# The last four forget-gate projections as 512-column products, a later latent spread, and two smaller moves, in a two-layer decoder trunk

## The edit

Four things are done. The last four forget-gate tiles become `wide`: ScalarE copies the second half of the bank, VectorE adds it to the first half and scales the sum. ScalarE's copies stand between its softmax and cast work, so that its casts of chunk 7 (`front(7)`, `back(7)`) come after the copies of the second and the third of these tiles. The products that spread the latent's factor move from the middle of an indexer tile to its end, and VectorE's `back(2)` moves ahead of the scaling that needs them. The low part of the back of an FFN1's first chunk moves from VectorE to GpSimd. The first 8 of the idle products between the first transposes are left out.

```diff
# GpSimd
                 power(l * 3)
+                split_back(l, 0)
# ScalarE
+                def last_tile_low(t):
+                    act.wait_ge(feat_mm, l * NFEAT + (FX + 5 + t))
+                    act.wait_ge(tsum_out, l * NWIDE + (5 + t))
+                    nc.scalar.copy(tlo[t], ps[:, FILLB + (FX + t) % 2, S:2 * S]).then_inc(last_low, 1)
                 for p in range(NPAIR + 2):
                     if p >= 2:
                         out_high(p - 2)
+                    if p == 0:
+                        last_tile_low(0)
                     if p < NPAIR:
                         probs(2 * p)
                         probs(2 * p + 1)
                     if p == 0:
-                        act.wait_ge(feat_mm, l * NFEAT + (FX + 5))
+                        last_tile_low(1)
                         front(7)
-                        act.wait_ge(feat_mm, l * NFEAT + (FX + 6))
+                        last_tile_low(2)
                         back(7)
                     if p == 1:
-                        act.wait_ge(feat_mm, l * NFEAT + NFEAT)
+                        last_tile_low(3)
                         front(8)
                         back(8)
# TensorE
-                    if n == 0:
-                        idle((8, 2)[b])
+                    if n == 0 and b == NB - 1:
+                        idle(2)
+                def last_tile(t, s, at):
+                    if t < 2:
+                        pe.wait_ge(tsum_out, l * NWIDE + (NWIDE - 1 + t))
+                    else:
+                        pe.wait_ge(last_sum, l * 4 + (t - 1))
+                    for k in range(KT):
+                        u = wide(FILLB + (FX + t) % 2, w(s, at + k * P, P), k)
+                    u.then_inc(feat_mm, 1)
-                tile(QI + 2, back(1), FRONT, latent_rows)
+                tile(QI + 2, back(1), FRONT)
+                latent_rows()
                 logits(0)
-                tile(FX + 4, front(5), UNIT, bank=FILLB)
-                tile(FX + 5, back(5), FRONT, bank=FILLB)
+                last_tile(0, front(5), UNIT)
+                last_tile(1, back(5), FRONT)
                 logits(1)
-                tile(FX + 6, front(6, 0), 0, bank=FILLB)
+                last_tile(2, front(6, 0), 0)
                 turn(0)
-                tile(FX + 7, front(6), UNIT, bank=FILLB)
+                last_tile(3, front(6), UNIT)
                 turn(1)
# VectorE
-                if g == G_FFN1:
-                    split_back(l, 0)
+                    if (f, phase) == (0, 0):
+                        dve.wait_ge(w_back, chunk(l, 0) + 1)
-                def tile_out(j, bank=GU):
-                    dve.wait_ge(feat_mm, l * NFEAT + j + 1)
-                    nc.vector.tensor_tensor(feat[:, j, :], ps[:, bank + j % 2, 0:S], rows[:, :], ALU.mult
-                                            ).then_inc(feat_out, 1)
+                def last_tile_out(t):
+                    dve.wait_ge(scaled_out, l * NWIDE + (5 + t))
+                    dve.wait_ge(last_low, l * 4 + (t + 1))
+                    nc.vector.tensor_tensor(tsum[t], ps[:, FILLB + (FX + t) % 2, 0:S], tlo[t], ALU.add
+                                            ).then_inc(last_sum, 1)
+                    dve.wait_ge(last_sum, l * 4 + (t + 1))
+                    nc.vector.tensor_tensor(feat[:, FX + 4 + t, :], tsum[t], rows[:, :], ALU.mult).then_inc(feat_out, 1)
                 front(2, (1,))
+                back(2)
                 dve.wait_ge(crows_mm, l + 1)
                 nc.vector.tensor_tensor(cn, ct, ps[:, CB, 0:S], ALU.mult).then_inc(cn_out, 1)
-                back(2)
                     if p == 0:
-                        tile_out(FX + 4, FILLB)
+                        last_tile_out(0)
                         front(7)
-                        tile_out(FX + 5, FILLB)
+                        last_tile_out(1)
                     if p == 1:
                         back(7)
-                        tile_out(FX + 6, FILLB)
+                        last_tile_out(2)
                         turned(0)
-                        tile_out(FX + 7, FILLB)
+                        last_tile_out(3)
                         turned(1)
```

More of the change, by code:

```diff
@@ L214, in trunk @@
         tlo_out, tsum_out, scaled_out = sems("tlo_out tsum_out scaled_out")
+        last_low, last_sum = sems("last_low last_sum")
         part_out, xg_out, fin_act = sems("part_out")[0], sems("xg_out0 xg_out1"), sems("fin_act")[0]
@@ L305, in split_front, with split_back @@
                                         ALU.subtract).then_inc(w_front, 1)
-            def split_back(l, m):
-                k = NF + m
+            def split_back(l, k):
                 s, at = k % 2, slice(FRONT, CHUNK)
-                pool.wait_ge(w_back, chunk(l, k))
+                if chunk(l, k):
+                    pool.wait_ge(w_back, chunk(l, k))
                 pool.wait_ge(hi_back, chunk(l, k) + 1)
@@ L357, in _ @@
                 scale(l, 1, 2)
-                split_back(l, 4)
+                split_back(l, NF + 4)
                 scale(l, 2, 3)
@@ L828, in tile @@
                         pe.wait_ge(qi_out, l * NQI + (j - 2))
[L829 to L832, removed]
                     for k in range(KT):
```

## What the kernel has to compute

```python
for l in range(DEPTH):                                    # DEPTH = 2
    h = h + 0.5 * swiglu(rms_norm(h, ffn1_norm[l]), ffn1_gate[l], ffn1_up[l], ffn1_down[l])
    h = h + token_mixing(rms_norm(h, mix_norm[l]), w_in[l], b_forget[l], ckv_norm[l],
                         w_uk[l], w_uv[l], w_out[l], rel_bias)
    h = h + 0.5 * swiglu(rms_norm(h, ffn2_norm[l]), ffn2_gate[l], ffn2_up[l], ffn2_down[l])
return rms_norm(h, final_norm)

# token_mixing
proj = h @ w_in
q_a, c_raw, q_i, k_i, w_i, qkv_f, f_logit = jnp.split(proj, points, axis=-1)
c_kv = rms_norm(c_raw, g_ckv)                             # the latent
log_f = jax.nn.log_sigmoid(f_logit + b_forget)
o_a = dsa_attention(q_a, c_kv, q_i, k_i, w_i, w_uk, w_uv, rel_bias)   # 8 heads, top-64 keys
o_f = fox_attention(qkv_f[:, :, 0], qkv_f[:, :, 1], qkv_f[:, :, 2], log_f)  # 8 heads, forget gate
return jnp.concatenate([o_a, o_f], axis=-1) @ w_out
```

## The kernel as it stood

| | |
|---|---|
| time, median of 3 runs | 1002.12 us (1002.12 to 1002.3) |
| the profiled execution: its own time, its span | 1002.46 us, 1000.5 us |
| granted TensorE clock, mean | 0.998 |
| busy share of the span | PE 99%, PEld 84%, DVE 76%, ACT 54%, POOL 14% |
| chain that ended last, by engine | PE 94%, DVE 3%, POOL 1%, ACT 1% |
| TensorE's waits in the trace | 1.3 us at the start; 1.3 us in two, before the spread of the latent's factor; 0.4 us before one low part of an FFN's hidden tile; 0.3 us for the input |

### One profiled run, no edit

One profiled execution on the slowest core, in us unless ns is written; L12 is line 12 of the kernel. 1 busy time (PEld: TensorE's weight loads), 2 busy tenths in 40 slices (PEclk: granted clock), 3 DMA queues, 4 the chain that ended last, 5 costly groups with the idle time before them and its releaser, 6 DMA issues.

```text
span 1000.5 us, 16509 instructions
## 1 busy us (share of the span) xinstructions
PE 989.8 (99%) x5631; PEld 842.5 (84%) x5631; DVE 759.5 (76%) x1523; ACT 538.6 (54%) x977; POOL 139.6 (14%) x155
## 2 busy tenths in 40 slices
PE   9999999999999999999999999999999999999997
PEld 8888888888878888888888888889887788888885
DVE  6887777688667887777788777777886688777775
ACT  5555555565565555555555555555755555555553
POOL 3000000018761000000000000000287500000001
PEclk9999999999999999999999999999999999999999
DMA  8665556775534655555536555554563546555541
GB/s 303 209 207 188 187 183 190 248 240 177 190 110 148 227 189 189 189 189 189 189 128 213 196 186 187 189 185 137 198 213 130 172 147 224 190 189 189 189 147 42
DMA packets 38164, 184.75 MB, mean 185 GB/s; under 512 B 3904, under 2 KB 8176, under 8 KB 23920
## 3 DMA queue, kind: packets, MB, share of 16 engines
q1 hardware_dynamic: 33408, 178.60, 54.0%
q10 hardware_dynamic: 4720, 5.67, 1.8%
HBM read 183.18 MB, written 2.64 MB: 186 GB/s over the span
## 4 chain that ended last, share of the span: by engine, by line
PE 94%; DVE 3%; POOL 1%; ACT 1%; DMA 0%; issue 0%; DVEq 0%
PE ps L645 33%; PE ps L646 17%; PE ps L639 12%; PE ps L641 12%; PE ps L640 12%; PE ps L897 1%; DVE xboth L1162 1%; PE ps L909 1%; PE ps L731 1%; POOL rstd L295 1%; PE ps L888 1%; PE ps L884 1%; DMA cst<-consts 0%; PE ps L655 0%; PE ps L659 0%
## 5 line engine op out<-in xcount | busy, mean ns | idle before, releaser
L645 PE MATMUL ps<-xboth,whi 128*128 128x512 f32 x1440 | 508.5, 395 | 0.0
L646 PE MATMUL ps<-xboth,wlo 128*128 128x256 f32 x1440 | 403.7, 280 | 0.0
L645 PEld LDWEIGHTS ps<-xboth,whi 128*128 128x128 f32 x1440 | 270.0, 188 | 64.7 <-issue 1.0
L646 PEld LDWEIGHTS ps<-xboth,wlo 128*128 128x128 f32 x1440 | 272.0, 189 | 3.5
L1120 DVE TENSOR_TENSOR wlo<-raw,whi 128x1024 fp32r<-128x1024 f32 (+1 forms) x214 | 250.6, 1206 | 5.7 <-ACT whi L386 5.7
L386 ACT CAST whi<-raw 128x1024 fp32r<-128x1024 f32 (+1 forms) x222 | 217.6, 1030 | 7.4 <-PE ps L641 7.4
L1126 DVE TENSOR_TENSOR wlo<-raw,whi 128x1024 fp32r<-128x1024 f32 (+1 forms) x110 | 132.2, 1202 | 98.8 <-ACT whi L390 98.8
L426 ACT ACTIVATE sig<-hg 128x256 f32<-128x256 f32 x88 | 36.9, 419 | 198.8 <-DVE hg L1207 182.2
L390 ACT CAST whi<-raw 128x1024 fp32r<-128x1024 f32 (+1 forms) x112 | 112.8, 1007 | 52.2 <-PE ps L641 52.0
L639 PE MATMUL ps<-whi,hhi 128*128 128x512 f32 x352 | 138.7, 394 | 0.4 <-DVE hlo L1226 0.4
L641 PE MATMUL ps<-whi,hlo 128*128 128x512 f32 x352 | 138.9, 395 | 0.0
(11 more groups left out here) (184 smaller groups left out, 1194.2 us busy)
## 6 DMA issues: line engine op xcount, KB each, us to landing
raw<-stream SPq DMA_DIRECT2D x111, 1024.0 KB, 5.1
raw<-stream SPq DMA_DIRECT2D x113, 512.0 KB, 3.6
decay<-table ACTq DMA_DIRECT2D x2, 1024.0 KB, 8.2
table<-table ACTq DMA_DIRECT2D x1, 1524.0 KB
X<-x SPq DMA_DIRECT2D x2, 512.0 KB, 5.3
bias<-table ACTq DMA_DIRECT2D x1, 1024.0 KB, 5.9
raw<-stream SPq DMA_DIRECT2D x2, 256.0 KB, 6.2
fgain<-final_gain ACTq DMA_DIRECT2D x1, 512.0 KB, 6.7
```

The costliest lines, as they stand in the source:

```text
L645: nc.tensor.matmul(ps[:, bank, :], a[0], xboth[:, k, :], start=k == 0, stop=False)
L646: return nc.tensor.matmul(ps[:, bank, 0:S], a[1], xhi[:, k, :], start=False, stop=k == KT - 1)
```

## A guess before measuring

The prediction took TensorE, busy for 99% of the span, as the bound. Gains of about 3.2 us less 2 to 2.5 us given back left about 0.9 us gained: 1001.2 us, between 998.8 and 1003.6, with chance 0.08 for slower.

## On the chip

The edit cost 0.52% of the run time.

The changed kernel is slower: 1007.78 us (1007.61 to 1007.89, 6 runs) against 1002.16 us (1002.07 to 1003.06) beside it, a ratio of 1.0052 with a 95% interval of 1.0042 to 1.0063. That is 5.6 us lost. The profiled execution took 1007.82 us with a span of 1006.0 us, against a span of 1000.5 us before, at a granted TensorE clock of 0.999.

What follows compares the result with a forecast made beforehand.

Steps and rivals of the forecast that it cites:

- The wide form saves little: Last forget-gate tiles on TensorE: as many columns as before, so 0.15 us for each of 8 tiles, some 0.8 us in all.
- Fewer idle products: Kernel start: without 8 idle products the second block's transposes start about 1.0 us earlier, the input having landed by then.
- The later latent spread: Latent factor's spread: moved later, it lets each layer's 0.64 us wait go, of which 0.5 us is counted twice.
- GpSimd's split of the first chunk's back: Second layer's FFN: the shorter VectorE queue ahead of it removes a wait of 0.4 us.
- The order around the last tiles: Chunk 7's later cast and split delay the first transposes' copy, so the second transposes wait: 1.0 us a layer lost.
- a little more: Exponential's table load in that stretch: if it comes late too, slightly over 1.0 us a layer; 2 to 2.5 us in all.
- The strongest way to the other side: VectorE falls behind; TensorE waits 2.5 us or more a layer at second transposes and first attention product: about 1004.5 us.
- gains of 3.2 us: Sum of the expected savings from wide tiles, earlier start, later latent spread and shorter VectorE queue: about 3.2 us.

## Afterwards

### Why the prediction was wrong

The prediction was 1001.2 us, most likely no clear difference; the kernel took 1007.78 us against 1002.16 us. **The main cause is the wide form of the last four tiles, with the copies and sums that it puts into the queues of ScalarE and VectorE: with these tiles put back alone, the kernel took 1003.14 us, 4.64 us less. The second cause is the subtraction moved to GpSimd: with that put back alone, it took 1005.74 us, 2.04 us less.** With both put back it took 1001.21 us.

1. *The wide form saves little, about 0.8 us in all.* Right. The columns are the same; from the first logits to the first transposes, three tiles gained 0.25 us (11.41 to 11.16 us), by which eight would gain about 0.7 us.

2. *Fewer idle products start the work 1.0 us earlier, since the input has landed.* The size was somewhat high: the first projection product started at 8.67 in place of 9.39, 0.72 us, and TensorE waited 0.6 us for the input in place of 0.3. With both costly parts put back, 0.37 us of it was left at the first hidden tile (22.28 in place of 22.65 us).

3. *The later latent spread gains 0.5 us a layer.* Right: 0.43 us in the first layer. The wait of 0.64 us went, and one of 0.26 us came, for the next tile's weights, which are split late.

4. *GpSimd's split of the first chunk's back removes a wait of 0.4 us.* This step failed in its sign. The wait of 0.4 us did go, but the prediction counted the shorter VectorE queue and did not ask which VectorE operations run while GpSimd subtracts for 2.4 us. The subtraction starts as soon as GpSimd has made the norm's factor, which is when VectorE makes the diagonal from that factor. One operation on the diagonal took 2.40 us in place of 0.29, TensorE waited 1.34 us at the spread in the second layer and 0.93 us in the first, and putting the split back gained 2.04 us. The Trainium skill's page "SBUF — State Buffer", section "SBUF: two separate sides", describes VectorE and GpSimd as sharing a port pair with an exclusive lock, held for a whole instruction, which a VectorE operation needs in a two-port mode or with two SBUF inputs; by that rule a held operation ends only after GpSimd's, and the trace agrees: 513.21 against 513.12 us. Which of the two conditions holds for the diagonal's operation, no run here shows.

5. *The order around the last tiles gives back 1.0 us a layer, 2 to 2.5 us in all.* The wait was foreseen and the term was mis-sized: the stretch lost 2.5 us a layer, 5.0 us in all (in the first layer +0.06 at the first transposes, +2.58 at the third logits). The prediction followed one path, ScalarE's late cast of chunk 7's back, VectorE's split of it and then the copy of the first transposes, and expected that copy at about 262.3; it ran at 263.41 us. Three things were left out:
   - The copy of the first tile comes ahead of the first exponential, and the table load of 1.28 us came behind that copy, where before it fell into ScalarE's idle time. The first exponential started at 253.31 us in place of 250.72, and with it the second tile's copy, the cast of chunk 7's front (255.33 in place of 252.49) and its split came late. The prediction knew of the load ("a little more") but priced it as small.
   - The sum of the second tile stands behind that split of the front, and the fourth tile needs it: a wait of 0.55 us that the prediction had not listed at all.
   - VectorE's queue was late as a whole. The cast of chunk 7's back was done at 259.93 us, but VectorE began its split only at 260.81, behind the split of the front, the second tile's sum and scaling and the step on the second logits. The split itself was no longer than before (1.90 us in place of 2.13, both beside GpSimd's addition of masks).

   The order is a large part of it but not all. With only the split of chunk 7's back moved behind the copy of the second transposes, the wide tiles kept, the kernel took 1005.56 us, 2.22 us less. The table load is indeed the first link to the fourth tile's wait: loaded early in addition, that wait vanished. Yet the kernel then took 1006.70 us: in its trace VectorE's scaling of the second tile meets GpSimd's addition of masks, takes 1.78 us in place of 0.42, and the second transposes wait 1.15 us. The new scaling reads its two inputs from SBUF, whereas the narrow form read one of them straight from PSUM. The same section of that page of the Trainium skill counts an operation with two SBUF inputs among those that need the shared pair, against a GpSimd operation that reads SBUF; the 1.78 us agree.

6. *The strongest way to the other side, 1004.5 us, was VectorE falling behind by 2.5 us or more a layer at the second transposes.* That is close to what happened (2.5 us a layer), but the time given for it was 3.3 us too low (by the prediction's own gains of 3.2 us, 2.5 us a layer is 1003.9 us). Of the 3.2 us of gains set against it, the 0.4 us on GpSimd was a loss of 2.0 us, and the earlier start and the later spread, counted at 2.0 us, were worth about 1.2 us (1001.21 against 1002.44 us with both costly parts put back).

What stays open: whether an order exists in which the wide tiles keep their 0.7 us. None of the three orders tried did: 1007.78 us as changed, 1005.56 us with the split moved, 1006.70 us with the early load in addition, against 1003.14 us with narrow tiles.

### What to carry to other kernels

Where TensorE is busy for 99% of the span, count columns and not instructions: a form with the same columns saved 0.08 us a tile, and what it added on the other engines cost 2.5 us a layer. When an operation moves into another engine's queue, follow every operation that stands behind it to the next TensorE step that needs one of them, a table load included. Before work is given to GpSimd, look in the timeline at what VectorE does in those microseconds: here a 2.4 us operation cost 2.0 us because a short operation of the critical chain met it.

### What the runs showed of the hardware

A VectorE operation that begins while a GpSimd instruction runs can be held until shortly after that instruction ends: the diagonal (2.40 us in place of 0.29, beside a subtraction of 2.38 us) ended 0.09 us after it, and the scaling (1.78 us in place of 0.42, beside an addition of 2.98 us) 0.29 us after it. Not every operation is held. In the changed kernel the second tile's sum, which reads one of its inputs from PSUM, took 0.41 us from 258.89, while GpSimd's product on the probabilities (1.59 us) ran from 257.85 to 259.44. It also goes the other way. With both parts put back, GpSimd's cast of a constant matrix (tri) took 1.53 us, beginning 0.16 us after a VectorE split of 1.22 us, where it had taken 0.71 us before, begun ahead of the split. The next split, begun while that cast still ran, then took 1.63 us. Timeline of that run:

```profile
16.17 1.22 DVE L1121 TENSOR_TENSOR wlo<-raw,whi 128x1024 fp32r<-128x1024 f32 x1
16.33 1.53 POOL L350 CAST tri<-pr 128x512 fp32r<-128x512 f32 x1 [1.05 <-DMA pr<-consts]
17.30 1.63 DVE L1127 TENSOR_TENSOR wlo<-raw,whi 128x1024 fp32r<-128x1024 f32 x1
```

A shift of a microsecond or two can thus change which operations meet, and an edit that only starts something earlier can cost time: the early table load cost 1.1 us.
